# Conditioning slabs of layer 1 in feed-forward's first stage: strips on TensorE replaced by sums on VectorE and ones-products

## The chip, the cores and the metric

The kernel runs on one core of one Trainium2 chip. The metric is the device time of one execution in microseconds (us), the median of several runs.

## What is computed

A backbone of two layers over 512 latent tokens and 256 context tokens of width 1024. Layer 0 mixes tokens with HGRN2, layer 1 with a Mamba-2 scan; each ends in a SwiGLU feed-forward of hidden width 2816. Each layer is modulated by a conditioning vector (`c` for latent tokens, `c_ctx` for context tokens), six vectors of 1024 per layer and kind of token. Cut to what matters here:

```python
silu_c, silu_cc = jax.nn.silu(c), jax.nn.silu(c_ctx)[None]
mod_l = jnp.split((silu_c @ ada_w[i] + ada_b[i])[:, None], 6, axis=-1)     # layer i
mod_c = jnp.split((silu_cc @ ada_w[i] + ada_b[i])[:, None], 6, axis=-1)
...
x_lat = x_lat + g2_l * swiglu(rmsnorm(x_lat, norm_w[i, 1]) * (1 + sc2_l) + sh2_l, ffn_w_in[i], ffn_w_out[i])

def swiglu(h, w_in, w_out):
    gate, up = jnp.split(h @ w_in, 2, axis=-1)
    return (jax.nn.silu(gate) * up) @ w_out
```

## The kernel before

**Products.** Activations lie feature-major: 128 features on the partitions, tokens along the row. A weight panel is 128 output features over all input features, in `raw` (two buffers). `load_panel` (line 289, queue of SP) loads it once the panel two before has been split (`lo`). `split_hi` on ScalarE (line 295) waits for the panel's landing (`raw0`, `raw1`) and for the product two before (`pan`), and rounds it into `whi`; `split_lo` on VectorE (line 299) subtracts it from the panel into `wlo`. TensorE (PE) then makes `product`: 8 blocks of three kinds of matmul (`whi` with `hhi`, `whi` with `hlo`, `wlo` with `hhi`), each in two halves of 384 tokens, 48 matmuls (line 312), into one of the two slots of `G` in PSUM. A semaphore `took` tells that a slot was read.

**Feed-forward of layer 0** is done in two halves `hf` of the hidden width. Each half has a first stage of FH = 11 passes `i` and a second stage (`down`) of 8 panels. A pass makes the gate product and the up product of 128 hidden features (`gate_up`). `ffn_loop` is what all engines run: a loop over the passes 0 to 9 and pass 10 written out behind it, as the panels loaded ahead change there; for PE pass 0 of the first half is `begin`, a `product_pair` that runs while the norm ahead of it is still being finished.

**Orders by hand.** Each engine follows its own list; what holds it are semaphores.
- SP, per pass: gate panel, up panel, slab. One queue, in that order.
- ScalarE, per pass: `split_hi` of the next gate panel, Silu of the gate into `act0` (line 1090), the copy of the slab's rows into `mrow1` (line 1092), `split_hi` of the next up panel, `mhi` (line 1097).
- VectorE, per pass: `split_lo` of the next gate panel, `split_lo` of the next up panel, `slab_out` (line 447), `mid0` = silu(gate) times up (line 1117), `mlo` (line 1121).

**Slabs.** The modulation of layer 1 needs `silu(c) @ ada_w[1]`, 6144 columns. It is worked off beside layer 0, 256 columns (a slab, 1 MB) at a time; 20 slabs fall into feed-forward's first stage, one in each of the passes 0 to 9 of both halves. `slab_load` (line 408) brings a slab into `adaf`, of which there is one, when PE has finished the product that read the slab before. `slab_rows` (`strips`, line 421) multiplies it at the end of the gate product: for each half of 128 columns 8 matmuls with the two columns of `csil` as weights, in four strips of the array, so that the two results lie as rows in four partial sums. ScalarE copies them to `mrow1`, and `slab_turn` (line 427) at the end of the up product adds the four partial sums and turns rows to columns with two small matmuls. `slab_out` on VectorE adds the bias and writes `mods`. `csil` holds, per partition and block of 128 inputs, silu(c) and silu(c_ctx).

Of the kernel before, what the change touches and what calls it, by code (L numbers as in the profile page):

```python
# [129 lines left out]
def memory(nc):  # L130
# [34 lines left out]
    for w in ("hi", "lo"):  # L165
# [6 lines left out]
        *[(n, (P, NBLK, CH)) for n in ("att0", "att1")], ("attS", (P, NBLK, P)),  # L172
        *[(f"sin{d}", (P, NCH, P)) for d in (0, 1)], *[(f"gl{d}", (P, NCH)) for d in (0, 1)],
        ("adaw", (P, KT, SLAB)))
    at_raw = m_at["raw0"] + 4 * KT * P
    run(at_raw, ("mrow0", (P, SLAB)))

    assert run(R, ("mhi", (P, FH, T), F32R), ("x1", (P, KT, T)), ("mlo", (P, FH, T), F32R),
               ("act0", (P, T)), ("mid0", (P, T)), ("mrow1", (P, SLAB)), ("adaf", (P, KT, SLAB))) <= N
    run(m_at["xin"], *[(f"hna{i}", (P, T)) for i in (0, 1)])  # L180
    run(m_at["mlo"], ("sqb0", (P, T)), ("sqb1", (P, T)), ("sumb", (P, T)))

# [20 lines left out]
def program(nc, x, c, ctx_x, c_ctx, ada_w, ada_b, norm_w, ffn_w_in, ffn_w_out, final_norm_w, hg_w_in, hg_lb,  # L203
            hg_norm_w, hg_w_out, ssm_w_in, ssm_conv_w, ssm_conv_b, ssm_dt_bias, ssm_a_log, ssm_d, ssm_norm_w,
            ssm_w_out, out):
    with ExitStack() as ctx:
# [7 lines left out]
        x_park0 = nc.dram_tensor("x_park0", (P, KT, T), F32, kind="Internal").ap()  # L214
        y_park = [nc.dram_tensor(f"y_park_{w}", (P, (GROUPS - 1) * GT, NLAT), F32R, kind="Internal").ap() for w in ("hi", "lo")]

        names = """clear rows xin0 xin1 xin2 xin3 xin4 xin5 adain slab0 slab1 slab2 slab3 raw0 raw1 small parked0 back0 back0q mrow parked1 back1 yout yin0 yin1 yin2 outd
            ident cols tpe tdve ada arows modev afac csil lbs hi lo pan took0 took1
            x sq sqd part gat ssum stat rstd rbc hn hhi hlo
            sig lf cum dif ex kd qk vtm kdtm step cp att sf sb osq osr osn turned og0 osp_hi osp_lo  # L220
# [94 lines left out]
                                    stop=(last and k == kt - 1 and i == 2))  # L315
            return ins

        def product_end(pe, tl, ins, rows=None, turn=None, at="adaw", copied=None):
            if rows is not None:
                ins = slab_rows(pe, tl, rows, at)  # L320
            if turn is not None:
                prev = tl + (-1)
                if copied is None:
                    pe.wait_ge(took[prev.slot], prev.turn + 1)
                else:
                    pe.wait_ge(s["mrow"], copied)
                ins = slab_turn(pe, tl, turn)
            ins.then_inc(s["pan"], 1)

        def product(pe, pn, tl, rhi, rlo, kt, segs, k_base=0, first=True, last=True, need=None,  # L330
                    rows=None, turn=None, between=None, at="adaw", copied=None):
# [8 lines left out]
            product_end(pe, tl, ins, rows, turn, at, copied)  # L340
# [31 lines left out]

        SUMS_AT, SPREAD_AT = 4, 10

        def product_pair(pe, N, pn, tl, segs, rows=None, turn=None, at="adaw"):


            product_begin(pe, pn, tl)
            for e in (0, 1):
                for k in range(KT + LAG):  # L380
                    if e == 0 and k == STREAM[N] + 1:
                        sums_pe(pe, N, 1, segs)
                    if e == 0 and k == STREAM[N] + 4:
                        spread_half(pe, N, 1, segs)
                    if k < KT:
                        pe.wait_ge(s["hlo"], 16 * N + 8 * e + k + 1)
                        ins = product_block(pe, pn, tl, m["hhi"], m["hlo"], k, KT, segs, half=e, apart=False)
                    if k == KT - 1:
                        if e:
                            product_end(pe, tl, ins)  # L390
                        elif rows is not None:
                            slab_rows(pe, tl, rows, at)
# [4 lines left out]
            product_end(pe, tl + 1, ins, turn=turn)  # L397

        LAG = 3
        STREAM = {1: 3, 2: 4, 3: 2, 4: 4}  # L400
# [635 lines left out]
        def ffn_at(l, hf):  # L1036
            return At((PAN_F0, PAN_F1)[l] + hf * (2 * FH + KT)), At((PAN_F0, TIL_F1)[l] + hf * (2 * FH + KT))

        def ffn_loop(eng, gate_up, down, last, l, begin=None):


            for hf in (0, 1):
                pn, tl = ffn_at(l, hf)
                done_before = (2 * l + hf) * FH
                peel = begin is not None and hf == 0
                if peel:
                    begin(pn, tl)
                with eng.Fori(1 if peel else 0, FH - 1) as i:
                    gate_up(At(pn.c, i), At(tl.c, i), i, i + done_before, KT, hf)
                gate_up(pn + 2 * (FH - 1), tl + 2 * (FH - 1), FH - 1, FH - 1 + done_before, FH, hf)  # L1050
                pn, tl = pn + 2 * FH, tl + 2 * FH
                with eng.Fori(0, KT // 2 - 1) as i:
                    for u in (0, 1):
                        down(At(pn.c + u, i), At(tl.c + u, i), i * 2 + u, FH, hf)
                if hf:
                    last(pn, tl)
                else:
                    for j in (KT - 2, KT - 1):
                        down(pn + j, tl + j, j, KT, hf)

        def ffn_tensor(pe, l, segs):
            def gate_up(pn, tl, i, cnt, ahead, hf):
                peeled = isinstance(i, int)
                slab = l == 0 and not peeled
                product(pe, pn, tl, m["hhi"], m["hlo"], KT, segs,
                        rows=i + (SL_F0 + hf * (FH - 1)) if slab else None, at="adaf")
                product(pe, pn + 1, tl + 1, m["hhi"], m["hlo"], KT, segs,
                        turn=m["mrow1"] if slab else None)

            def begin(pn, tl):  # L1070
                slab = l == 0
                product_pair(pe, 1 + 2 * l, pn, tl, segs, rows=SL_F0 if slab else None,
                             turn=m["mrow1"] if slab else None, at="adaf")
# [9 lines left out]
            ffn_loop(pe, gate_up, down, last, l, begin)  # L1083

        def ffn_scalar(act, l, segs):
            nt = segs[-1][0] + segs[-1][1]

            def gate_up(pn, tl, i, cnt, ahead, hf):
                split_hi(act, pn + 2, ahead)
                ins = act.activation(as_halves(m["act0"][:, 0:nt], nt), g_tokens(tl.slot, nt), ACT.Silu)  # L1090
                if l == 0 and not isinstance(i, int):
                    ins = act.activation(in_row(m["mrow1"]), slab_rows_of(tl.slot), ACT.Copy)
                ins.then_inc(took[tl.slot], 1)
                split_hi(act, pn + 3, ahead)
                up = tl + 1
# [11 lines left out]
        def ffn_vector(dve, l, segs):  # L1107
            nt = segs[-1][0] + segs[-1][1]

            def gate_up(pn, tl, i, cnt, ahead, hf):  # L1110
                split_lo(dve, pn + 2, ahead)
                split_lo(dve, pn + 3, ahead)
                up = tl + 1
                dve.wait_ge(took[tl.slot], tl.turn + 1)
                if l == 0 and not isinstance(i, int):
                    slab_out(dve, up, 1, i * 2 + 2 * (SL_F0 - SL_HGO + hf * (FH - 1)))
                dve.tensor_tensor(as_halves(m["mid0"][:, 0:nt], nt), as_halves(m["act0"][:, 0:nt], nt),  # L1117
                                  g_tokens(up.slot, nt), ALU.mult)\
                    .then_inc(took[up.slot], 1)
# [2 lines left out]
                                  m["mid0"][:, 0:nt],  # L1122
                                  f32(m["mhi"][:, bass.ds(i, 1), 0:nt]).rearrange("p a t -> p (a t)"),
                                  ALU.subtract).then_inc(s["mlo"], 1)
                dve.wait_ge(s["mlo"], cnt + 1)
                if hf and isinstance(i, int):
                    no_squares(dve, 2 * l + 2, nt)

            def down(pn, tl, j, ahead, hf):
# [2 lines left out]
                if hf:  # L1132
                    add_square(dve, 2 * l + 2, j, tl.slot, 0, nt)

            def last(pn, tl):
# [4 lines left out]
            ffn_loop(dve, gate_up, down, last, l)  # L1140

        def add_gated(dve, tl, j, l, part, segs, e=None, bank=0):

# [7 lines left out]
        def ffn_sync(sp, l):  # L1151
            w_in, w_out = ffn_w_in[l], ffn_w_out[l]

            def gate_up(pn, tl, i, cnt, ahead, hf):
                load_panel(sp, pn, cols_of(w_in, i * P + hf * FH * P), KT)
                load_panel(sp, pn + 1, cols_of(w_in, i * P + (FFN + hf * FH * P)), KT)
                if l == 0 and not isinstance(i, int):
                    slab_load(sp, 1, i * SLAB + (SL_F0 - SL_HGO + hf * (FH - 1)) * SLAB, pn + (-2), to="adaf")

            def down(pn, tl, j, ahead, hf):  # L1160
                load_panel(sp, pn, cols_of(w_out[hf * FH * P:(hf + 1) * FH * P, :], j * P), FH)
# [920 lines left out]
        def _(dve):  # L2082
# [144 lines left out]
```

## Time and profile before

| | |
|---|---|
| median of 3 runs | 2178.46 us (2177.14 to 2186.66) |
| profiled execution | 2187.35 us, span 2185.6 us |
| granted TensorE clock, mean | 0.98 |
| PE, VectorE (DVE), ScalarE (ACT) busy | 96%, 50%, 38% of the span |
| feed-forward of layer 0 | about 605 to 1195 us of the span |

The span runs from the first to the last instruction of the profiled execution. Busy time is what an engine spent in instructions; a busy PE is not PE at its peak, as matmuls are pipelined. Times in rows are us from the start of the span, unless marked as ns. L312 is line 312 of the kernel. PEld is the weight load of PE, SPq a DMA issued by SP. "x32" counts records, and an f32 matmul shows as two. In a row of the timeline "[5.2 <-X]" is idle time of the engine ahead of the row and what ended it.

### The profile page before, as it was taken

To read this page: it belongs to the slowest core of one execution; us is meant where nothing else is said; L and a number is where in the kernel's file an instruction comes from. 1 tells how busy PE (TensorE), PEld (TensorE's weight loads), DVE (VectorE), ACT (ScalarE), POOL (GpSimd) and SP (SyncE) were. 2 spreads that over 40 slices of the span, in tenths; PEclk is the share of its full clock that TensorE was granted. 3 is DMA by queue.
4 is the path that set the end of the run, shared out by engine and by line. 5 is a ranking of instruction groups with operands and counts; after the bars stand their busy time and mean duration, and the time that the engine had idled before them with its cause. 6 is when DMAs were issued, how large, how long until landed. Compare 5 with 4: busy or idle time off the path is not lost.

```text
span 2185.6 us, 33798 instructions
## 1 busy us (share of the span) xinstructions
PE 2103.5 (96%) x13385; PEld 1878.7 (86%) x13400; DVE 1088.0 (50%) x1602; ACT 825.0 (38%) x1278; POOL 49.7 (2%) x78
## 2 busy tenths in 40 slices
PE   6999999999999999999999989999998999999998
PEld 4899999998989999999999877787775788888887
DVE  6655655557452222222233777777777644333334
ACT  3544433434232221122221553838383425522222
POOL 1000000000000000000000100000001000000000
PEclk8999999999999999999999899999999999999999
DMA  7422222223333322233321221121215232332331
GB/s 273 155 88 64 82 83 84 88 62 114 116 106 114 113 87 70 87 116 115 97 69 46 87 58 39 49 86 48 86 48 194 85 89 79 98 110 86 96 109 65
DMA packets 297512, 204.42 MB, mean 94 GB/s; under 512 B 5012, under 2 KB 289037, under 8 KB 295629
## 3 DMA queue, kind: packets, MB, share of 16 engines
q1 hardware_dynamic: 293965, 180.03, 27.2%
q0 software_dynamic: 3456, 23.09, 2.7%
q8 instruction: 68, 1.11, 0.2%
q14 instruction: 23, 0.19, 0.0%
HBM read 189.47 MB, written 13.63 MB: 93 GB/s over the span
## 4 chain that ended last, share of the span: by engine, by line
PE 83%; DVE 8%; ACT 5%; issue 2%; ACTq 0%; DMA 0%; SPq 0%; POOL 0%; DVEq 0%
PE G L312 70%; PE G L421 2%; ACT e L1422 1%; PE S L1547 1%; PE S L775 1%; DVE acc L1578 1%; PE S L746 1%; PE S L1543 1%; DVE wlo L299 1%; ACT whi L295 1%; DVE hlo L656 1%; DVE hn L647 1%; PE G L427 1%; PE S L1745 1%; PE S L770 1%
## 5 line engine op out<-in xcount | busy, mean ns | idle before, releaser
L312 PE MATMUL G<-hhi,whi 128*128 128x384 f32 (+2 forms) x2336 | 726.9, 369 | 31.0 <-DVE hlo L656 18.3
L312 PE MATMUL G<-hhi,wlo 128*128 128x384 f32 (+2 forms) x2336 | 680.9, 349 | 0.0
L312 PE MATMUL G<-hlo,whi 128*128 128x384 f32 (+2 forms) x2336 | 680.1, 349 | 0.0
L299 DVE TENSOR_TENSOR wlo<-raw,whi 128x1024 fp32r<-128x1024 f32 (+1 forms) x225 | 288.2, 1281 | 760.7 <-ACT whi L295 760.4
L295 ACT ACTIVATE whi<-raw 128x1024 fp32r<-128x1024 f32 (+1 forms) x225 | 249.1, 1107 | 951.3 <-PE G L312 474.6
L312 PEld LDWEIGHTS G<-hhi,whi 128*128 128x128 f32 x2336 | 422.9, 191 | 97.5 <-issue 43.0
L312 PEld LDWEIGHTS G<-hhi,wlo 128*128 128x128 f32 x2336 | 432.9, 190 | 20.0
L312 PEld LDWEIGHTS G<-hlo,whi 128*128 128x128 f32 x2336 | 433.3, 190 | 17.6
L312 PE MATMUL G<-mhi,whi 128*128 128x384 f32 (+2 forms) x550 | 165.6, 346 | 0.0
L312 PE MATMUL G<-mlo,whi 128*128 128x384 f32 (+2 forms) x550 | 165.2, 345 | 0.0
L312 PE MATMUL G<-mhi,wlo 128*128 128x384 f32 (+2 forms) x550 | 165.2, 345 | 0.0
L1578 DVE SCALAR_TENSOR_TENSOR acc<-xpad,colC,acc 128x770 f32<-128x770 f32 (+1 forms) x96 | 93.7, 976 | 32.6 <-ACT acc L1454 25.3
L312 PEld LDWEIGHTS G<-mhi,whi 128*128 128x128 f32 x550 | 101.2, 188 | 6.2
L312 PEld LDWEIGHTS G<-mlo,whi 128*128 128x128 f32 x550 | 101.2, 188 | 6.0
L312 PEld LDWEIGHTS G<-mhi,wlo 128*128 128x128 f32 x550 | 101.2, 188 | 5.9
L627 POOL TENSOR_TENSOR rstd<-stat,mhalf 128x6 f32<-128x6 f32 (+3 forms) x21 | 27.7, 1317 | 2002.0 <-DVE stat L622 2002.0
L1422 ACT ACTIVATE e<-S,shiftT 128x128 f32<-128x128 f32 x256 | 69.7, 391 | 8.5 <-PE S L1734 8.0
L1097 ACT ACTIVATE mhi<-mid 128x768 f32 (+3 forms) x44 | 32.5, 739 | 95.8 <-DVE mid L1117 95.8
L1148 DVE SCALAR_TENSOR_TENSOR x<-G,mods,x 128x384 f32 (+7 forms) x99 | 49.2, 534 | 20.1 <-PE G L312 18.5
L1121 DVE TENSOR_TENSOR mlo<-mid,mhi 128x768 f32 (+3 forms) x44 | 36.3, 826 | 44.2 <-ACT mhi L1097 44.2
L928 DVE SCALAR_TENSOR_TENSOR sin<-sin,gl,S 128x128 f32<-128x128 f32 x160 | 54.9, 348 | 6.7 <-PE S L746 1.6
L580 ACT ACTIVATE hhi<-hn,mods 128x128 fp32r<-128x128 f32 (+2 forms) x64 | 30.2, 504 | 45.4 <-DVE hn L647 45.4
(288 smaller groups left out, 2085.3 us busy)
## 6 DMA issues: line engine op xcount, KB each, us to landing
raw<-in_ffn_w_in_dram SPq DMA_DIRECT2D x88, 512.0 KB, 3.7
raw<-in_ffn_w_out_dram SPq DMA_DIRECT2D x32, 704.0 KB, 4.5
raw<-in_ssm_w_in_dram SPq DMA_DIRECT2D x41, 512.0 KB, 3.8
raw<-in_hg_w_in_dram SPq DMA_DIRECT2D x40, 512.0 KB, 3.7
adaw<-in_ada_w_dram SPq DMA_DIRECT2D x20, 1024.0 KB, 5.2
adaf<-in_ada_w_dram SPq DMA_DIRECT2D x20, 1024.0 KB, 5.0
raw<-in_ssm_w_out_dram SPq DMA_DIRECT2D x16, 512.0 KB, 3.9
ada<-in_ada_w_dram SPq DMA_DIRECT2D x2, 2048.0 KB, 13.3
```

Source lines behind the costliest of these rows:

```text
L295: act.activation(whi[pn.slot][:, 0:kt, :], raw[pn.slot][:, 0:kt, :], ACT.Copy).then_inc(s["hi"], 1)
L299: dve.tensor_tensor(wlo[pn.slot][:, 0:kt, :], raw[pn.slot][:, 0:kt, :], f32(whi[pn.slot][:, 0:kt, :]), ALU.subtract).then_inc(s["lo"], 1)
L312: ins = pe.matmul(G[:, tl.slot, g0:g0 + n], w[pn.slot][:, k, :], r[:, k_base + k, t0:t0 + n], start=(first and k == 0 and i == 0), stop=(l ...
L421: ins = pe.matmul(to[o:o + 2, :], m["csil"][:, k, :], w[:, k, :], start=(k < STRIPS), stop=(k >= KT - STRIPS))
L580: ins = act.activation(m["hhi"][:, k, t0:t0 + n], hn_of(N, v)[:, t0:t0 + n], ACT.Identity, bias=mod(l, 3 * i, k, g))
L627: pool.tensor_tensor(m["rstd"][:, b0:b1], m["stat"][:, b0:b1], m["mhalf"][:, b0:b1], ALU.pow)\
L928: dve.scalar_tensor_tensor(to, sin[d][:, cc, :], gl[d][:, cc:cc + 1], new, ALU.mult, ALU.add).then_inc(own, 1)
L1097: act.activation(m["mhi"][:, bass.ds(i, 1), 0:nt].rearrange("p a t -> p (a t)"), m["mid0"][:, 0:nt], ACT.Copy).then_inc(s["mhi"], 1)
L1121: dve.tensor_tensor(m["mlo"][:, bass.ds(i, 1), 0:nt].rearrange("p a t -> p (a t)"), m["mid0"][:, 0:nt], f32(m["mhi"][:, bass.ds(i, 1), 0:n ...
L1148: ins = dve.scalar_tensor_tensor(xj, G[:, tl.slot, g0:g0 + n], gate, xj, ALU.mult, ALU.add)
L1422: ins = act.activation(block(m[f"e{d}{r}"][:, :], b), block(S[:, d, :], b), ACT.Exp, bias=m["shiftT"][:, b, bass.ds(q * HPG + (d * NH + hh ...
L1578: dve.scalar_tensor_tensor(m["acc"][:, 0:n], xpad[ci % 2][:, k:k + n], m["colC"][:, bass.ds(conv_tile(kind, i, g) + k * CONV_TILES, 1)], m ...
```

## The change

The slabs of this stage are no longer multiplied on PE in strips. `slab_sums` on VectorE forms, for each of the two conditioning columns, the sum over the 8 blocks of slab block times that block's scalar per partition (`asum0`, `asum1`, 128x256 each): 16 operations, the first of each chain a tensor_scalar, the others scalar_tensor_tensor, each counted in a new semaphore `asumd` and each waiting for the one before it in its chain. It stands last in VectorE's list of a pass (passes 0 to 9), behind `mlo`, and waits for the slab and for the pass's up product. One pass later, at the end of the up product, `slab_columns_of` sums over the partitions with four matmuls against a column of ones, straight into the place where `slab_out` reads. `slab_rows`, ScalarE's copy and `slab_turn` are gone from this stage, and so are the slab's parts of `product_pair`.

`slab_load` now waits until the sums of the slab before are complete; for the first slab it waits for `tick`, a memset that VectorE does behind the norm. Pass 0 of the second half is written out ahead of the loop on PE, and pass 0 of both halves on VectorE (`alone`).

The diff, cut:

```diff
+    run(m_at["sq0"], *[(f"asum{c}", (P, SLAB)) for c in (0, 1)], ("tick", (P, 1)))
...
-        def product_end(pe, tl, ins, rows=None, turn=None, at="adaw", copied=None):
+        def product_end(pe, tl, ins, rows=None, turn=None, at="adaw", copied=None, sums=None):
...
+            if sums is not None:
+                ins = slab_columns_of(pe, tl, sums)
             ins.then_inc(s["pan"], 1)
...
-        def product_pair(pe, N, pn, tl, segs, rows=None, turn=None, at="adaw"):
+        def product_pair(pe, N, pn, tl, segs):
...
+        def slab_sums(dve, a, pn):
+            dve.wait_ge(s["adain"], (a + SL_F0) * 16 + 16)
+            dve.wait_ge(s["pan"], pn.n + 1)
+            for k in range(KT):
+                for c_ in (0, 1):
+                    total, w, f = m[f"asum{c_}"][:, :], m["adaf"][:, k, :], m["csil"][:, k, c_:c_ + 1]
+                    if k == 0:
+                        ins = dve.tensor_scalar(total, w, f, None, ALU.mult)
+                    else:
+                        dve.wait_ge(s["asumd"], a * (2 * KT) + (2 * (k - 1) + c_ + 2))
+                        ins = dve.scalar_tensor_tensor(total, w, f, total, ALU.mult, ALU.add)
+                    ins.then_inc(s["asumd"], 1)
+
+        def slab_columns_of(pe, tl, a):
+            pe.wait_ge(s["asumd"], a * (2 * KT) + (2 * KT + 1))
+            for b in (0, 1):
+                for c_ in (0, 1):
+                    ins = pe.matmul(spare(tl.slot, 0)[:, 2 * b + c_:2 * b + c_ + 1], block(m[f"asum{c_}"][:, :], b),
+                                    ones[:, :], start=True, stop=True)
+            return ins
...
-        def ffn_loop(eng, gate_up, down, last, l, begin=None):
+        def ffn_loop(eng, gate_up, down, last, l, begin=None, alone=False):
...
-                peel = begin is not None and hf == 0
-                if peel:
+                peel = alone or begin is not None and hf == 0
+                if begin is not None and hf == 0:
                     begin(pn, tl)
+                elif peel:
+                    gate_up(pn, tl, 0, done_before, KT, hf)
...
         def ffn_tensor(pe, l, segs):
             def gate_up(pn, tl, i, cnt, ahead, hf):
-                peeled = isinstance(i, int)
-                slab = l == 0 and not peeled
-                product(pe, pn, tl, m["hhi"], m["hlo"], KT, segs,
-                        rows=i + (SL_F0 + hf * (FH - 1)) if slab else None, at="adaf")
+                slab = l == 0 and not (isinstance(i, int) and i == 0)
+                product(pe, pn, tl, m["hhi"], m["hlo"], KT, segs)
                 product(pe, pn + 1, tl + 1, m["hhi"], m["hlo"], KT, segs,
-                        turn=m["mrow1"] if slab else None)
+                        sums=i + (hf * (FH - 1) - 1) if slab else None)
...
                 ins = act.activation(as_halves(m["act0"][:, 0:nt], nt), g_tokens(tl.slot, nt), ACT.Silu)
-                if l == 0 and not isinstance(i, int):
-                    ins = act.activation(in_row(m["mrow1"]), slab_rows_of(tl.slot), ACT.Copy)
...
                 dve.wait_ge(took[tl.slot], tl.turn + 1)
-                if l == 0 and not isinstance(i, int):
-                    slab_out(dve, up, 1, i * 2 + 2 * (SL_F0 - SL_HGO + hf * (FH - 1)))
+                if l == 0 and not first:
+                    slab_out(dve, up, 1, (i + (SL_F0 - SL_HGO + hf * (FH - 1) - 1)) * 2)
...
+                if l == 0 and not last:
+                    slab_sums(dve, i + hf * (FH - 1), pn + 1)
                 dve.wait_ge(s["mlo"], cnt + 1)
...
                 load_panel(sp, pn, cols_of(w_in, i * P + hf * FH * P), KT)
                 load_panel(sp, pn + 1, cols_of(w_in, i * P + (FFN + hf * FH * P)), KT)
                 if l == 0 and not isinstance(i, int):
-                    slab_load(sp, 1, i * SLAB + (SL_F0 - SL_HGO + hf * (FH - 1)) * SLAB, pn + (-2), to="adaf")
+                    a = i + hf * (FH - 1)
+                    sp.wait_ge(s["asumd"], a * (2 * KT) + 1)
+                    slab_load(sp, 1, a * SLAB + (SL_F0 - SL_HGO) * SLAB, pn + (-2), to="adaf")
...
             norm_dve(dve, m["x1"], 1, SEGS, 0, 1, lambda v: ended_dve(dve, 1, SEGS, 0, 2, True, v, slab=KT - 2))
+            dve.memset(m["tick"][:, :], 0.0).then_inc(s["asumd"], 1)
             ffn_vector(dve, 0, SEGS)
```

## Rows read from the trace of the kernel before

**Rows 1.** The page, busy time of each engine: us, share, instructions.

```profile
PE 2103.5 (96%) x13385; PEld 1878.7 (86%) x13400; DVE 1088.0 (50%) x1602; ACT 825.0 (38%) x1278; POOL 49.7 (2%) x78
```

**Rows 2.** The chain that ended last, whole span: start, length, piece.

```profile
722.82 8.52 PE G L312 x48
731.68 8.43 PE G L312 x48
...
804.80 116.59 PE G L312 x672
```

**Rows 3.** Timeline of one pass, all engines: start, length, engine, line, operation.

```profile
722.75 0.62 PE L312 MATMUL G<-hhi,whi 128*128 128x384 f32 x2
722.88 1.06 ACT L295 ACTIVATE whi<-raw 128x1024 fp32r<-128x1024 f32 x1 [5.23 <-PE G L421]
723.02 0.37 SPq L408 DMA_DIRECT2D adaf<-in_ada_w_dram  x1
...
723.98 1.23 DVE L299 TENSOR_TENSOR wlo<-raw,whi 128x1024 fp32r<-128x1024 f32 x1 [5.20 <-ACT whi L295]
...
724.54 0.37 ACT L1092 ACTIVATE mrow<-G 128x256 f32<-128x256 f32 x1
...
725.37 9.20 SPq L289 DMA_DIRECT2D raw<-in_ffn_w_in_dram  x2
...
731.54 0.59 PE L312 MATMUL G<-hhi,whi 128*128 128x384 f32 x2
731.72 1.06 ACT L295 ACTIVATE whi<-raw 128x1024 fp32r<-128x1024 f32 x1 [6.80 <-PE G L427]
...
736.10 0.96 DVE L1121 TENSOR_TENSOR mlo<-mid,mhi 128x768 f32 x1 [1.13 <-ACT mhi L1097]
...
749.82 0.59 PE L312 MATMUL G<-hhi,whi 128*128 128x384 f32 x2
```

**Rows 4.** VectorE: one line's durations (ns min/median/max), then two timeline rows.

```profile
L656 DVE SCALAR_TENSOR_TENSOR hlo<-hn,mods,hhi x64: 344/480/620, 608.5 to 1816.0; 128x256 fp32r<-128x256 f32 x32, 128x384 fp32r<-128x384 f32 x16, 128x128 fp32r<-128x128 f32 x16
...
626.32 0.75 DVE L656 SCALAR_TENSOR_TENSOR hlo<-hn,mods,hhi 128x128 fp32r<-128x128 f32 x2 [0.22 <-ACT hhi L580]
...
108.92 2.65 DVE L928 SCALAR_TENSOR_TENSOR sin<-sin,gl,S 128x128 f32<-128x128 f32 x7
```

**Rows 5.** DMA issues: slabs of the page, then one panel and one slab.

```profile
adaf<-in_ada_w_dram SPq DMA_DIRECT2D x20, 1024.0 KB, 5.0
...
L289 SPq DMA_DIRECT2D raw<-in_hg_w_in_dram x1: 368/368/368, 155.9 to 155.9; - x1
DMA to landing us min/median/max: 3.7/3.7/3.7
...
L408 SPq DMA_DIRECT2D adaw<-in_ada_w_dram x1: 582/582/582, 156.3 to 156.3; - x1
DMA to landing us min/median/max: 6.2/6.2/6.2
```

**Rows 6.** Timeline at the end of the norm and of the first pair.

```profile
635.88 0.75 DVE L656 SCALAR_TENSOR_TENSOR hlo<-hn,mods,hhi 128x128 fp32r<-128x128 f32 x2 [0.21 <-ACT hhi L580]
...
637.59 1.06 ACT L295 ACTIVATE whi<-raw 128x1024 fp32r<-128x1024 f32 x1 [1.75 <-PE G L312]
...
640.14 0.59 PE L312 MATMUL G<-hhi,whi 128*128 128x384 f32 x2
```

**Rows 7.** Timeline of PE at the sums of the norm, and the matmul behind them.

```profile
601.40 0.77 PE L592 MATMUL S<-ones,sumb 128*128 128x1 f32 x6
602.03 0.42 PE L312 MATMUL G<-hhi,whi 128*128 128x384 f32 x1
```

**Rows 8.** One gap of PE (timeline), then 1 us windows behind it, PEclk granted.

```profile
1320.50 1.00 PE L312 MATMUL G<-hhi,whi 128*128 128x384 f32 x2 [2.84 <-DVE wlo L299]
...
1321.00:1322.00 1.00, 1.00 (x5) 1.00 (x4) 1.00 (x1) 0.00 (x0) 0.00 (x0) 0.50 0.27 44
...
1324.00:1325.00 1.00, 1.00 (x8) 1.00 (x7) 0.86 (x2) 0.00 (x0) 0.00 (x0) 1.00 0.70 182
```

More of the change, by code:

```diff
@@ L178, in memory @@
     assert run(R, ("mhi", (P, FH, T), F32R), ("x1", (P, KT, T)), ("mlo", (P, FH, T), F32R),
-               ("act0", (P, T)), ("mid0", (P, T)), ("mrow1", (P, SLAB)), ("adaf", (P, KT, SLAB))) <= N
+               ("act0", (P, T)), ("mid0", (P, T)), ("adaf", (P, KT, SLAB))) <= N
     run(m_at["xin"], *[(f"hna{i}", (P, T)) for i in (0, 1)])
@@ L215, in program @@
         y_park = [nc.dram_tensor(f"y_park_{w}", (P, (GROUPS - 1) * GT, NLAT), F32R, kind="Internal").ap() for w in ("hi", "lo")]
-        names = """clear rows xin0 xin1 xin2 xin3 xin4 xin5 adain slab0 slab1 slab2 slab3 raw0 raw1 small parked0 back0 back0q mrow parked1 back1 yout yin0 yin1 yin2 outd
+        names = """clear rows xin0 xin1 xin2 xin3 xin4 xin5 adain slab0 slab1 slab2 slab3 raw0 raw1 small parked0 back0 back0q mrow asum asumd parked1 back1 yout yin0 yin1 yin2 outd
             ident cols tpe tdve ada arows modev afac csil lbs hi lo pan took0 took1
@@ L327, in product_end @@
                 ins = slab_turn(pe, tl, turn)
+            if sums is not None:
+                ins = slab_columns_of(pe, tl, sums)
             ins.then_inc(s["pan"], 1)
         def product(pe, pn, tl, rhi, rlo, kt, segs, k_base=0, first=True, last=True, need=None,
-                    rows=None, turn=None, between=None, at="adaw", copied=None):
+                    rows=None, turn=None, between=None, at="adaw", copied=None, sums=None):
             product_begin(pe, pn, tl, first)
@@ L339, in product @@
                     between(k)
-            product_end(pe, tl, ins, rows, turn, at, copied)
+            product_end(pe, tl, ins, rows, turn, at, copied, sums)
         def product_ending(pe, N, pns, tls, rhi, rlo, kt, segs, need, k_base=(0, 0), rows=None, turn=None, used=None):
@@ L390, in product_pair @@
                             product_end(pe, tl, ins)
-                        elif rows is not None:
-                            slab_rows(pe, tl, rows, at)
                     if k == LAG and e == 0:
@@ L396, in product_pair @@
                         ins = product_block(pe, pn + 1, tl + 1, m["hhi"], m["hlo"], k - LAG, KT, segs, half=e, apart=False)
-            product_end(pe, tl + 1, ins, turn=turn)
+            product_end(pe, tl + 1, ins)
         LAG = 3
@@ L1062, in gate_up @@
             def gate_up(pn, tl, i, cnt, ahead, hf):
-                peeled = isinstance(i, int)
-                slab = l == 0 and not peeled
-                product(pe, pn, tl, m["hhi"], m["hlo"], KT, segs,
-                        rows=i + (SL_F0 + hf * (FH - 1)) if slab else None, at="adaf")
+                slab = l == 0 and not (isinstance(i, int) and i == 0)
+                product(pe, pn, tl, m["hhi"], m["hlo"], KT, segs)
                 product(pe, pn + 1, tl + 1, m["hhi"], m["hlo"], KT, segs,
-                        turn=m["mrow1"] if slab else None)
+                        sums=i + (hf * (FH - 1) - 1) if slab else None)
             def begin(pn, tl):
-                slab = l == 0
-                product_pair(pe, 1 + 2 * l, pn, tl, segs, rows=SL_F0 if slab else None,
-                             turn=m["mrow1"] if slab else None, at="adaf")
+                product_pair(pe, 1 + 2 * l, pn, tl, segs)
             def down(pn, tl, j, ahead, hf):
@@ L1081, in last @@
                                need=lambda i, k: pe.wait_ge(s["mlo"], (2 * l + 2) * FH))
-            ffn_loop(pe, gate_up, down, last, l, begin)
+            ffn_loop(pe, gate_up, down, last, l, begin, alone=l == 0)
         def ffn_scalar(act, l, segs):
@@ L1110, in gate_up @@
             def gate_up(pn, tl, i, cnt, ahead, hf):
+                first, last = isinstance(i, int) and i == 0, isinstance(i, int) and i == FH - 1
                 split_lo(dve, pn + 2, ahead)
@@ L1124, in gate_up @@
                                   ALU.subtract).then_inc(s["mlo"], 1)
+                if l == 0 and not last:
+                    slab_sums(dve, i + hf * (FH - 1), pn + 1)
                 dve.wait_ge(s["mlo"], cnt + 1)
-                if hf and isinstance(i, int):
+                if hf and last:
                     no_squares(dve, 2 * l + 2, nt)
@@ L1133, in down, with ended @@
                     add_square(dve, 2 * l + 2, j, tl.slot, 0, nt)
-            def last(pn, tl):
+            def ended(pn, tl):
                 if l == 0:
@@ L1138, in last @@
                 ending_dve(dve, 2 * l + 2, segs, l, 5, l == 0)
-            ffn_loop(dve, gate_up, down, last, l)
+            ffn_loop(dve, gate_up, down, ended, l, alone=l == 0)
         def add_gated(dve, tl, j, l, part, segs, e=None, bank=0):
```

## The prediction

> **What bounds the kernel now.** I read the page's busy table first: PE is busy for 96% of the span, VectorE for half, ScalarE for 38% [rows 1]. So time is won only by taking work off PE, and lost wherever PE is made to wait. The chain that ended last says the same of feed-forward's first stage: it is one product after another, 48 matmuls each, 8.52 us for a gate panel and 8.43 us for an up panel, and it carries no DMA, ScalarE or VectorE piece of any length [rows 2]. Where no slab work lies between products, 14 of them take 116.59 us, 8.33 us each, 16.66 us for a pair [rows 2].
>
> Then I read the timeline of one pass (gate i, up i, the load of slab i+1), because the change moves work between engines and the order of each queue decides who waits. Up begins at 722.75, the next gate at 731.54 and the gate after that at 749.82: a pass is 18.28 us [rows 3]. So the slab's strips, its turn and their bubbles cost 18.28 - 16.66 = 1.62 us of PE per pass. What the reader should take from these rows is the order on SP. The slab load goes out 0.27 us after the strips end (723.02), since it waits only for PE to have read the old slab. The gate panel for two products later is *behind it in the same queue* and goes out at 725.37, when `split_lo` has freed its buffer [rows 3]. Nobody waits for either.
>
> **What leaves and what comes on PE.** Twenty times 1.62 us of strips and turns go. Twenty ones-products come, four matmuls each against a 128x128 block. The nearest row is the sums of the norm: three such matmuls (six records) stand in the stream from 601.40 to 602.03, 0.63 us [rows 7], so four are 0.84 us. PE's own pass becomes 16.66 + 0.84 = 17.50 us, 0.78 us less, and if nothing else changed the 20 slabs would give about 15 us. ScalarE loses 20 copies of 128x256, which nothing waited for. The peeled first passes hold the same instructions as the loop's, so I cost them at nothing.
>
> **The sums on VectorE.** Sixteen operations of 128x256 f32, in two chains that take turns, each waiting for the one two before it. A scalar_tensor_tensor of 128x256 takes 0.48 us (the median form of the row), and a pair of 128x128 (0.34) and 128x256 takes 0.75 us rather than 0.82, so operations that don't depend on their neighbour start about 0.08 us before it ends: 0.40 us from start to start [rows 4]. Seven that each need the one before take 2.65 us, 0.384 us from start to start for a duration of 0.348 [rows 4], so a full dependence would cost 0.48 + 0.036 = 0.516 us. Two chains in turn are nearer to the first. I take 15 x 0.40 + 0.48 = 6.5 us, and 8.2 us as the upper bound.
> The Trainium skill, VectorE: DVE Perf Modes, The DRAIN you can't avoid, says that a VectorE operation does not start until the one before it has emptied the pipe; by that the sums take 16 x 0.48 = 7.7 us and the total below grows by some 22 us, but the overlapping pairs of rows 4 disagree with it.
>
> VectorE itself has room: `mlo` starts at 736.10 for 0.96 us, and there is nothing until the next split [rows 3]. So the sums are hidden from VectorE's point of view. What is not hidden is who waits for them.
>
> **The wait that is added.** SP may load slab i+1 only when the sums of slab i are complete, because there is one `adaf`. Before, that load waited for strips that end with gate i. Now it waits for sums that come after up i has ended and after everything else in VectorE's list. Queued behind that wait on SP are the panels of gate i+2 and up i+2, whose buffers are free much earlier. For the gate panel wait `split_hi`, behind it on ScalarE the Silu and the next `split_hi`, `split_lo`, and PE. That closes a ring in which PE has no part:
> - `split_hi` of a gate panel to `split_hi` of the up panel, with the Silu between: 1.66 us (722.88 to 724.54, where the copy stood) [rows 3].
> - from there through `split_lo`, slab_out, `mid`, `mhi` and `mlo` to the first sum: 736.10 - 731.72 = 4.38, and 0.88 of `mlo`: 5.26 us [rows 3].
> - the sums: 6.48 us.
> - SP's reaction: 0.16 us (`split_lo` ends 725.21, panel issued 725.37) [rows 3].
> - the slab and behind it the panel, landed. A slab alone lands in 5.0 us [rows 5]. Both at once the trace shows in the other order only: panel issued at 155.9, slab at 156.3, the first landed after 3.7 and the second after 6.2 us, so 1.5 MB are in 6.6 us after the first issue, and the first was not disturbed by the second [rows 5]. I take 6.6 us. Lower bound 5.0 us (with the slab), upper 5.0 + 3.7 = 8.7 us (only after it).
> - ScalarE's reaction, 0.13 us (722.75 to 722.88) [rows 3].
>
> Sum: 1.66 + 5.26 + 6.48 + 0.16 + 6.60 + 0.13 = 20.29 us. That is longer than PE's 17.50 us and longer than the old 18.28 us. So the stage is paced by this ring: PE idles some 2.8 us per pass ahead of each gate panel, waiting for `split_lo`.
> The Trainium skill, DMA: Bandwidth & Descriptors, Rules for kernel authors, advises to issue a DMA early and to wait on its semaphore late, so that its fixed cost is overlapped; this change issues two panels late because of a slab ahead of them, and before it the trace agrees with the advice (no wait for a panel in the pass).
>
> **First panels.** Slab 0 now waits for `tick`, behind the norm in VectorE's list: the last `hlo` ends at 636.63 [rows 6], slab out at about 636.85, panel of gate 1 in at 643.45, its `split_hi` at 643.58 instead of 637.59, and PE starts gate 1 another 2.46 us later (`split_hi` start to `split_lo` end is 722.88 to 725.21, and 0.13), at 646.04 instead of 640.14: +5.9 us [rows 3, 6].
>
> **The sum.** First half: `split_hi` of gate 10 at 643.58 + 9 x 20.29 = 826.19, PE at 828.65; before, 640.14 + 9 x 18.28 = 804.66. That is +24.0, and +0.84 for the ones-product of the last panel: +24.8 us. Second half: its first pass has no slab work (-1.62); slab 10 is loaded without a wait, so the first late panel is gate 2, whose PE start is 0.18 + 5.26 + 6.48 + 0.16 + 6.60 + 0.13 + 2.46 = 21.27 us after gate 1's, and eight rings of 20.29 follow: 183.6 against 9 x 18.28 = 164.5. That is +19.1 - 1.62 + 0.84 = +18.3 us. Down and everything later is untouched. Together +43.1 us: 2187.35 (the profiled execution, span 2185.6 and 1.75 around it) becomes 2230.5. That execution is 8.9 us above the median of the runs shown, so on the median it is 2178.46 + 43.1 = 2221.6 us.
>
> **Clock.** PE's new gaps are as long as one that cost clock before: after 2.84 us of idling, up to 1320.5, the granted clock stood at 0.50, 1.2 GHz, and was back at 1.00 by 1324, after about 3 us [rows 8]. Half of 3 us lost makes PE's pass 19.05 us, still within the ring, so I add nothing.
>
> **Rivals.**
> 1. *The sums run one after another* (0.516 us each): the ring is 22.0 us, +1.74 on 18 of them, 2253 us. For it: each operation carries a wait. Against: the wait is for the operation two before.
> 2. *The panel lands with the slab*: ring 18.7 us, -1.6 on 19, 2191 us. For it: half a megabyte more is little beside 5.0 us. Against: 6.6 us in rows 5.
> 3. *The clock falls for long* after each gap, by 4 to 5 us of work: PE's pass is then up to 22 us, ring and PE take turns, some 0.9 us more per pass, 2238 us. The profile shows 3 us after the nearest gap.
> 4. *No panel is late* (the other side). The place is SP's order, the point where it decides is a ring of 17.50 us: the sums would have to take 3.7 us, 0.23 us an operation. Then each pass gains 0.78 us: with the first panel still 5.9 us late the total is -8 us, 2170 us, and if `tick` holds nothing either, -15 us, 2164 us. For it: VectorE is idle half the time. Against: no row shows a 128x256 operation near 0.23 us.
>
> **How the numbers follow.** A measurement of this kernel tells about 0.5% from no change, 10.9 us. My own case (ring 19.3 to 21.6 us) 0.64; rival 1 0.13; rival 2 0.08, half of it within 0.5%; rival 3 0.06; the panel only after the slab (8.7 us, 2262 us) 0.03, left out of the range; rival 4 0.06, half below and half within. Faster 0.03, same 0.07, slower 0.90. The likeliest time is 2222 us; the range runs from rival 2 to rival 1 with 2 us of rounding, 2191 to 2255 us.
>
> **What would show it.** In the profile after: PE idle before gate panels until `wlo`, 18 times some 2.8 us (less where the clock has fallen), passes of about 20.3 us; `split_hi` of gate panels waiting for the DMA of `raw`; slab and panel issued back to back at the end of the sums, which start 5.4 us after up ends and last 6.5 us; L421 gone from this stage and a ones-product of 0.84 us in its place. It is wrong if SP issues the gate panel before the slab, or if the panel lands well under 6 us after the slab's issue.

## The result and the profile after

The changed kernel takes 2229.91 us (median of 4 runs, 2223.24 to 2235.13) against 2177.99 us (4 runs): a ratio of 1.0224, 95% interval 1.0203 to 1.0245. By that ratio it is 48.8 us slower, by the two medians 51.9; 43.1 were forecast. The profiled execution took 2235.13 us (span 2233.2), 47.8 more than the profiled one before.

The page first: span, busy time of each engine, and the chain that ended last, by engine and by line. They answer to [rows 1] and [rows 2].

```profile
span 2233.2 us, 33267 instructions
...
PE 2112.5 (95%) x12825; PEld 1895.5 (85%) x12840; DVE 1209.2 (54%) x1923; ACT 818.4 (37%) x1258; POOL 49.8 (2%) x78
...
PE 75%; DVE 10%; ACT 7%; issue 4%; DMA 3%; SPq 1%; ACTq 0%; DVEq 0%; POOL 0%
```

Strips and turns are gone (560 fewer matmul records), and yet PE's busy time rose by 9 us. Less work and more busy time means that the same matmuls ran longer, so the clock is to be looked at as well as the waits. VectorE has 121 us more to do. In the chain PE has 75% of the span (83% before), and DMA has 3% (0% before).

Next the waits from 640 to 1150 us, where the changed stage lies (what waited, for what: total us, times, longest us).

```profile
ACT whi L296 <- DMA raw<-in_ffn_w_in_dram: 260.5, 19, 14.4
...
PE G L313 <- DVE wlo L300: 34.9, 10, 6.4
PEld G L313 <- ACT act L1112: 32.6, 9, 6.8
ACT whi L296 <- PE G L454: 16.7, 10, 7.0
```

Nineteen times ScalarE's `split_hi` waits for a panel to land: ten gate panels of the first half, nine of the second, as the ring of the forecast has it. PE, however, shows a gap only ten times, not some eighteen. What lies between shows in a timeline of two passes in a row (start, length, engine, line; L296 is `split_hi`, L300 `split_lo`, L409 the slab load, L290 the panel load, L454 the ones-products). It answers to [rows 3].

```profile
684.31 1.06 ACT L296 ACTIVATE whi<-raw 128x1024 fp32r<-128x1024 f32 x1 [14.08 <-DMA raw<-in_ffn_w_in_dram]
...
685.96 1.05 ACT L296 ACTIVATE whi<-raw 128x1024 fp32r<-128x1024 f32 x1
...
686.76 1.00 PE L313 MATMUL G<-hhi,whi 128*128 128x384 f32 x2 [3.22 <-DVE wlo L300]
...
690.33 0.96 DVE L1142 TENSOR_TENSOR mlo<-mid,mhi 128x768 f32 x1 [1.13 <-ACT mhi L1117]
...
691.20 0.61 DVE L444 TENSOR_SCALAR asum<-adaf,csil 128x256 f32<-128x256 f32 x2
...
691.73 5.63 DVE L447 SCALAR_TENSOR_TENSOR asum<-adaf,csil,asum 128x256 f32<-128x256 f32 x14
...
697.53 0.37 SPq L409 DMA_DIRECT2D adaf<-in_ada_w_dram  x1
...
698.44 1.59 SPq L290 DMA_DIRECT2D raw<-in_ffn_w_in_dram  x2
...
704.27 1.06 ACT L296 ACTIVATE whi<-raw 128x1024 fp32r<-128x1024 f32 x1 [14.10 <-DMA raw<-in_ffn_w_in_dram]
...
705.94 0.95 PE L454 MATMUL G<-ones,asum 128*128 128x1 f32 x8
...
706.75 0.60 PE L313 MATMUL G<-hhi,whi 128*128 128x384 f32 x2
...
706.93 1.06 ACT L296 ACTIVATE whi<-raw 128x1024 fp32r<-128x1024 f32 x1 [0.90 <-PE G L454]
```

From one gate panel's `split_hi` to the next, 684.31 to 704.27, is the ring, 19.96 us: 1.65 to the up panel's `split_hi`, 5.24 to the first sum, 6.16 of sums (691.20 to 697.36), 0.17 to the slab's issue, and 6.74 from there to the next `split_hi`. In the next pass the gate panel is in at 704.27, but PE is *still in the product before*. The up panel's `split_hi` has to wait for that product and its ones-product, until 706.93 instead of 705.92. That pass is 20.90 us (the others of its kind 20.8 to 21.3).

Why PE is late there shows in windows of 2 us behind its gap (PE, PEld, DVE, ACT, POOL busy, granted clock, DMA share, GB/s).

```profile
686.00:688.00 2.00, 1.24 (x4) 1.25 (x5) 1.58 (x2) 1.01 (x2) 0.00 (x0) 0.50 0.00 0
688.00:690.00 2.00, 2.00 (x8) 2.00 (x7) 1.20 (x3) 0.68 (x1) 0.00 (x0) 0.50 0.00 0
690.00:692.00 2.00, 2.00 (x7) 2.00 (x7) 1.67 (x4) 0.17 (x1) 0.00 (x0) 0.50 0.00 0
692.00:694.00 2.00, 2.00 (x13) 2.00 (x13) 2.00 (x6) 0.00 (x0) 0.00 (x0) 0.99 0.00 0
```

Behind the gap of 3.22 us the clock stands at 0.50 (1.2 GHz) until about 692. PE needs 20.1 us for the pass, 686.76 to 706.89 (end of the ones-products), where it needs 17.57 at full clock. So the passes alternate. One begins with a gap, and its product is slow; the next has no gap, as PE comes late itself, and its product is fast; PE is then early again and meets the next gap. Eight passes of the first half take 163.93 us (663.03 to 826.96), eight of the second 164.41 (973.68 to 1138.09): 20.5 us each.

The first panel of the stage, in the timeline (`tick` is L2181); it answers to [rows 6].

```profile
636.38 0.06 DVE L2181 MEMSET tick<- 128x1 f32 x1
...
636.63 0.37 SPq L409 DMA_DIRECT2D adaf<-in_ada_w_dram  x1
...
637.54 1.76 SPq L290 DMA_DIRECT2D raw<-in_ffn_w_in_dram  x2
...
643.46 1.06 ACT L296 ACTIVATE whi<-raw 128x1024 fp32r<-128x1024 f32 x1 [7.81 <-DMA raw<-in_ffn_w_in_dram]
...
645.90 1.00 PE L313 MATMUL G<-hhi,whi 128*128 128x384 f32 x2 [6.45 <-DVE wlo L300]
```

PE starts gate 1 at 645.90; 646.04 was forecast, 640.14 it was before.

### The profile page after: what moved, and what is told of

Same layout as the page of the kernel before. It is cut to its first block, busy times and chain, and to the rows that moved or that the text cites. A ratio compares the mean times of both kernels' runs of the same rounds, so it can differ in the third digit from the quotient of the medians.

```text
span 2233.2 us, 33267 instructions
## 1 busy us (share of the span) xinstructions
PE 2112.5 (95%) x12825; PEld 1895.5 (85%) x12840; DVE 1209.2 (54%) x1923; ACT 818.4 (37%) x1258; POOL 49.8 (2%) x78
## 4 chain that ended last, share of the span: by engine, by line
PE 75%; DVE 10%; ACT 7%; issue 4%; DMA 3%; SPq 1%; ACTq 0%; DVEq 0%; POOL 0%
PE G L313 62%; DMA raw<-in_ffn_w_in_dram 3%; ACT whi L296 2%; DVE wlo L300 2%; ACT e L1447 1%; PE S L799 1%; DVE acc L1603 1%; DVE asum L447 1%; PE S L1572 1%; PE S L770 1%; PE S L1568 1%; PE G L422 1%; DVE hlo L680 1%; DVE hn L671 1%; DMA adalo<-in_ada_w_dram 1%
## 5 line engine op out<-in xcount | busy, mean ns | idle before, releaser
L313 PE MATMUL G<-hhi,whi 128*128 128x384 f32 (+2 forms) x2336 | 734.5, 373 | 66.9 <-DVE wlo L300 41.8
L313 PE MATMUL G<-hlo,whi 128*128 128x384 f32 (+2 forms) x2336 | 688.5, 353 | 0.0
L300 DVE TENSOR_TENSOR wlo<-raw,whi 128x1024 fp32r<-128x1024 f32 (+1 forms) x225 | 288.2, 1281 | 687.4 <-ACT whi L296 687.1
L296 ACT ACTIVATE whi<-raw 128x1024 fp32r<-128x1024 f32 (+1 forms) x225 | 249.0, 1107 | 1004.8 <-PE G L313 478.1
L313 PEld LDWEIGHTS G<-hhi,whi 128*128 128x128 f32 x2336 | 431.3, 194 | 131.5 <-issue 39.2
L313 PEld LDWEIGHTS G<-hhi,wlo 128*128 128x128 f32 x2336 | 439.6, 193 | 20.2
L313 PEld LDWEIGHTS G<-hlo,whi 128*128 128x128 f32 x2336 | 440.6, 194 | 17.3
L447 DVE SCALAR_TENSOR_TENSOR asum<-adaf,csil,asum 128x256 f32<-128x256 f32 x280 | 112.5, 478 | 0.0
L1142 DVE TENSOR_TENSOR mlo<-mid,mhi 128x512 f32 (+3 forms) x44 | 36.3, 825 | 44.0 <-ACT mhi L1117 44.0
```

Of the source, the lines that this page charges most:

```text
L296: act.activation(whi[pn.slot][:, 0:kt, :], raw[pn.slot][:, 0:kt, :], ACT.Copy).then_inc(s["hi"], 1)
L300: dve.tensor_tensor(wlo[pn.slot][:, 0:kt, :], raw[pn.slot][:, 0:kt, :], f32(whi[pn.slot][:, 0:kt, :]), ALU.subtract).then_inc(s["lo"], 1)
L313: ins = pe.matmul(G[:, tl.slot, g0:g0 + n], w[pn.slot][:, k, :], r[:, k_base + k, t0:t0 + n], start=(first and k == 0 and i == 0), stop=(l ...
L447: ins = dve.scalar_tensor_tensor(total, w, f, total, ALU.mult, ALU.add)
L1142: dve.tensor_tensor(m["mlo"][:, bass.ds(i, 1), 0:nt].rearrange("p a t -> p (a t)"), m["mid0"][:, 0:nt], f32(m["mhi"][:, bass.ds(i, 1), 0:n ...
```

## The experiments

All start from the changed kernel. Ratios are against the kernel before, run on the same chip beside them. The theory under test is the ring: slab i+1 waits for the sums of slab i, and the gate panel waits behind it on SP. The rivals are the work that came (the sums on VectorE, the ones-products on PE) as the cause, and PE's clock.

**1. The slab one pass later in SP's queue.** Same sums, same ones-products, same DMAs. Each slab goes out behind the panels of the pass after, so that the sums that it waits for are done when SP comes to it.

```diff
-                if l == 0 and not isinstance(i, int):
-                    a = i + hf * (FH - 1)
+                if l == 0 and not (isinstance(i, int) and i == 0):
+                    a = i + (hf * (FH - 1) - 1)
...
-            ffn_loop(sp, gate_up, down, last, l)
+            ffn_loop(sp, gate_up, down, last, l, alone=l == 0)
```

> The changed kernel, but SP issues slab i behind the panels of pass i+1 instead of ahead of them; same wait, same sums, same one slab buffer. If the time is lost because panels queue behind the slab's wait, no panel is late, passes take PE's own 17.6 us and the total is 2178 - 0.8 - 18 x 0.71 - 1.6 + 2 x 0.9 = about 2165 us (ratio 0.994). If the time is lost to the sums themselves (VectorE beside PE, memory shared) or to the ones-products, it stays near 2230 us.

Measured: 2169.1 us (6 runs, 2168.01 to 2173.22) against 2182.59 (11 runs), ratio 0.9942 (0.9928 to 0.9957): faster than the changed kernel, and by 0.6% faster than the kernel before. The chain from 660 to 720 us holds nothing but products:

```profile
670.95 16.78 PE G L313 x96
687.73 0.79 PE G L454 x8
688.52 16.78 PE G L313 x96
705.30 0.79 PE G L454 x8
```

A pass is 17.57 us, 0.71 less than the 18.28 of [rows 3]. For 20 slabs that is 14.2 us, and 12.7 is what the ratio gives. So it isn't the work that came: the same 16 operations per slab stand in VectorE's list, and nobody waits for them.

```profile
640.38 0.61 DVE L444 TENSOR_SCALAR asum<-adaf,csil 128x256 f32<-128x256 f32 x2
640.90 5.62 DVE L447 SCALAR_TENSOR_TENSOR asum<-adaf,csil,asum 128x256 f32<-128x256 f32 x14
646.45 1.22 DVE L300 TENSOR_TENSOR wlo<-raw,whi 128x1024 fp32r<-128x1024 f32 x1
646.70 0.37 SPq L409 DMA_DIRECT2D adaf<-in_ada_w_dram  x1
```

Here `split_lo` stands right behind the sums (646.45), in the place that they delay, and PE still doesn't wait. What made the kernel slower is the order on SP. The windows of 640 to 800 us, first the changed kernel and then this one:

```profile
640.00:800.00 160.00, 144.50 (x793) 144.27 (x794) 82.99 (x167) 28.83 (x32) 0.00 (x0) 0.91 0.32 101
```

```profile
640.00:800.00 160.00, 160.00 (x949) 160.00 (x948) 94.04 (x193) 32.98 (x36) 0.00 (x0) 1.00 0.40 122
```

In the changed kernel PE is idle for 15.5 of 160 us, at a mean clock of 0.91; here it is never idle, at 1.00.

**2. Half as many sums again.** Eight more operations behind the sixteen, which the next slab load waits for as well. Their results are used by nothing.

```diff
+            for k in range(KT // 2):
+                for c_ in (0, 1):
+                    dve.wait_ge(s["asumd"], a * (3 * KT) + (2 * (KT + k - 1) + c_ + 2))
+                    dve.scalar_tensor_tensor(m[f"more{c_}"][:, :], m["adaf"][:, k, :], m["csil"][:, k, c_:c_ + 1],
+                                             m[f"asum{c_}"][:, :], ALU.mult, ALU.add).then_inc(s["asumd"], 1)
...
-                    sp.wait_ge(s["asumd"], a * (2 * KT) + 1)
+                    sp.wait_ge(s["asumd"], a * (3 * KT) + 1)
```

> The changed kernel with 24 instead of 16 operations per slab on VectorE ahead of the release of the slab buffer; the 8 extra results are not used. If the ring through the sums sets the pass, it grows by 8 x 0.39 = 3.1 us to 23.1 us and the total by some 48 us to 2278 us. If VectorE's work is hidden and something else paces the stage, the total stays at 2230 us.

Measured: 2281.65 us (2277.87 to 2282.86), ratio 1.045 (1.043 to 1.047). In the timeline the eight take 3.25 us, and from one `split_lo` of a gate panel (L301) to the next is 23.07 us:

```profile
664.42 1.23 DVE L301 TENSOR_TENSOR wlo<-raw,whi 128x1024 fp32r<-128x1024 f32 x1 [7.97 <-ACT whi L297]
...
676.30 3.25 DVE L453 SCALAR_TENSOR_TENSOR more<-adaf,csil,asum 128x256 f32<-128x256 f32 x8
...
679.73 0.37 SPq L410 DMA_DIRECT2D adaf<-in_ada_w_dram  x1
```

19.96 and some 3.2 for the eight operations are 23.1: the sums' length goes into the ring in full. PE's share of the pass, 20.1 us even at the lower clock, no longer counts in it.

**3. Four times the ones-products.** A ring in which PE has no part should not notice more work on PE.

```diff
-            for b in (0, 1):
+            for b in (0, 1) * 4:
```

> The changed kernel with the four ones-matmuls of each slab done four times (same results), some 1.6 us more PE work per pass. If PE idles in the ring and the long gaps cost clock, which makes PE late in every second pass, shorter gaps keep the clock at 2.4 GHz, all passes take the ring's 20.0 us, and the total falls by about 5 us to 2225 us although PE does more. If PE's work is on the path, it grows by 20 x 1.6 = 32 us to 2262 us. If the clock plays no part, it stays within 3 us of 2230 us.

Measured: 2277.09 us (2276.33 to 2279.34), ratio 1.0434 (1.0415 to 1.0453). None of the three expectations holds. The timeline and the windows of 2 us show why:

```profile
664.14 4.69 PE L454 MATMUL G<-ones,asum 128*128 128x1 f32 x32
...
668.87 1.06 ACT L296 ACTIVATE whi<-raw 128x1024 fp32r<-128x1024 f32 x1 [4.08 <-PE G L454]
```

```profile
664.00:666.00 2.00, 2.00 (x20) 2.00 (x18) 1.23 (x1) 0.78 (x2) 0.00 (x0) 1.00 0.00 1
666.00:668.00 2.00, 2.00 (x13) 2.00 (x14) 0.00 (x0) 0.00 (x0) 0.00 (x0) 0.62 0.00 0
668.00:670.00 2.00, 2.00 (x8) 2.00 (x9) 0.04 (x1) 1.06 (x1) 0.00 (x0) 0.50 0.00 0
670.00:672.00 2.00, 2.00 (x7) 2.00 (x7) 2.00 (x3) 0.00 (x0) 0.00 (x0) 0.50 0.00 0
```

Sixteen ones-products in a row take 4.69 us rather than four times 0.91, and the granted clock falls to 0.50 during and behind them, though PE has no gap there. The up panel's `split_hi` waits 4.08 us for them. So this edit made PE's pass longer than the ring, and it says nothing about how much room PE had. It was also longer than planned: where the clock stayed at 1.00 the sixteen took 3.63 us, 2.7 more than the 0.91 of four and not 1.6, and no fall of the clock followed them there.

```profile
821.63 3.63 PE L454 MATMUL G<-ones,asum 128*128 128x1 f32 x32
```

What it leaves is that the lower clock is on the path once PE's pass is long enough.

**4. `tick` ahead of the norm.** Slab 0 then goes out some 30 us sooner.

```diff
-            norm_dve(dve, m["x1"], 1, SEGS, 0, 1, lambda v: ended_dve(dve, 1, SEGS, 0, 2, True, v, slab=KT - 2))
             dve.memset(m["tick"][:, :], 0.0).then_inc(s["asumd"], 1)
+            norm_dve(dve, m["x1"], 1, SEGS, 0, 1, lambda v: ended_dve(dve, 1, SEGS, 0, 2, True, v, slab=KT - 2))
```

> The changed kernel with the tick set ahead of the norm instead of behind it. If the first slab's wait holds the first panel, gate 1 starts at 639.3 instead of 645.9 us, the late panel is then gate 2 as in the second half, PE starts it at about 660.3 instead of 665.5 us, and the total is 5 us less, 2225 us. If the first wait is hidden by the norm, nothing changes: 2230 us.

Measured: 2220.65 us (2207.37 to 2225.24), ratio 1.0162 (1.013 to 1.0194). That is 9.3 us less than the changed kernel by the medians and 13.5 by the ratios, where 5 were expected. In the timeline the slab goes out at 606.40, gate 1 is not late, and the first late panel is that of gate 2:

```profile
606.40 0.37 SPq L409 DMA_DIRECT2D adaf<-in_ada_w_dram  x1
...
636.47 0.61 PE L313 MATMUL G<-hhi,whi 128*128 128x384 f32 x2 [0.41 <-DVE wlo L300]
...
654.33 1.06 ACT L296 ACTIVATE whi<-raw 128x1024 fp32r<-128x1024 f32 x1 [14.08 <-DMA raw<-in_ffn_w_in_dram]
```

Gate 1 starts 9.43 us sooner than in the changed kernel. The last `hlo` of the norm starts at 632.28 there and at 635.68 in the changed kernel, 3.40 us of the 9.43 (in this execution PE's granted clock was lower for a shorter time in the norm). The other 6.03 us are `tick`'s; 5.9 were forecast. In the rest of the first half the passes alternate as before (654.33, 674.26, 695.73, 715.52).

So the total holds more than `tick`'s share, and the second half shows what. There six passes in a row take 119.43 us (968.01 to 1087.44, from `split_hi` to `split_hi`), 19.9 each, close to the ring's 19.96, though PE has no other work than in the changed kernel. The clock fell in this stretch too, but for a shorter time: behind a gap of 3.14 us (970.46) it was back at 1.00 by 974, behind one of 2.37 us (1010.31) by 1015, and behind one of 2.40 us (1050.27) it stayed there. Only behind the last, of 2.11 us (1070.08), it stood at 0.50 until 1076, and the pass after that one took 21.32 us. Below are the timeline at the last two gaps, then windows of 1 us behind the first.

```profile
1050.27 0.61 PE L313 MATMUL G<-hhi,whi 128*128 128x384 f32 x2 [2.40 <-DVE wlo L300]
...
1070.08 1.00 PE L313 MATMUL G<-hhi,whi 128*128 128x384 f32 x2 [2.11 <-DVE wlo L300]
...
972.00:973.00 1.00, 1.00 (x5) 1.00 (x4) 0.90 (x2) 0.00 (x0) 0.00 (x0) 0.50 0.00 0
...
974.00:975.00 1.00, 1.00 (x8) 1.00 (x7) 0.97 (x2) 0.00 (x0) 0.00 (x0) 1.00 0.00 0
```

**5. More work on PE, to shorten its gaps.** Ten more matmuls of 384 tokens at the head of each up product that has a ones-product, repeats of the first kind; the block is started anew behind them.

```diff
+            for _ in range(5 if sums is not None else 0):
+                for g0, t0, w_ in halves(segs):
+                    pe.matmul(G[:, tl.slot, g0:g0 + w_], whi[pn.slot][:, 0, :], rhi[:, 0, t0:t0 + w_], start=True, stop=True)
```

> The changed kernel, with the first block's first kind of matmul (two of 128x384) done five times more at the head of each up product that ends in ones-products; the results are the same. PE has 10 x 0.174 = 1.7 us more to do in 20 passes. If PE idles in a ring of 20.0 us and gaps of 3.2 us cost clock, which makes PE late in every second pass, the gaps shrink to some 1.5 us or less, the clock stays at 1.00, every pass takes 20.0 us, and the total is about 5 us under the changed kernel (ratio to before 1.020). If PE's work is on the path, it is 35 us above it (1.038). If the clock plays no part, only the last passes' 3.4 us show (1.024).

Measured: 2231.94 us (2223.41 to 2243.41) against 2181.07, ratio 1.0241 (1.0196 to 1.0286). The total excludes that PE's work is paid for, but not either of the other two. The trace says more. From 704 us on the gaps of the first half are short; below two rows of the timeline and the windows' row of 640 to 800 us:

```profile
728.39 0.61 PE L313 MATMUL G<-hhi,whi 128*128 128x384 f32 x2 [1.41 <-DVE wlo L300]
...
748.33 0.61 PE L313 MATMUL G<-hhi,whi 128*128 128x384 f32 x2 [0.52 <-DVE wlo L300]
```

```profile
640.00:800.00 160.00, 151.18 (x864) 150.79 (x865) 83.24 (x167) 28.89 (x32) 0.00 (x0) 0.97 0.31 97
```

The mean clock of 640 to 800 us is 0.97, not 0.91. Five passes from 725.94 to 826.54 take 100.6 us, 20.12 each, and none is of the 21 us kind, though PE does 1.7 us *more* in each. So in the stretch where the clock stayed up, the ring sets the pass, close to its 19.96 us (in two of the five ScalarE still waited for PE ahead of the up panel's `split_hi`, 0.22 and 0.25 us). But the gap of 6.23 us ahead of gate 1 cost clock as before, so did one of 1.54 us (686.65), and so did two short ones of the second half, of 1.01 (1037.72) and 1.34 us, one of which this row of the timeline shows by its 1.00 us for two matmuls (0.61 above):

```profile
1079.35 1.00 PE L313 MATMUL G<-hhi,whi 128*128 128x384 f32 x2 [1.34 <-DVE wlo L300]
```

Each of those two was followed by a pass of 21.8 us or more (1055.09 to 1076.90 and 1096.61 to 1118.47, from `split_hi` to `split_hi`), and the total doesn't show the gain of the others.

**6. The order of experiment 1 with the 24 operations of experiment 2.** The edit is both diffs.

> The kernel with the slab behind the next panels (e1_order), with 24 instead of 16 operations per slab; the 8 extra results are not used. If VectorE's sums are covered wherever no panel queues behind them, 9.3 us of sums still end some 2 us ahead of the last moment for the next gate panel's split, and the total stays within 3 us of e1_order (ratio 0.994 to 0.996). If the sums cost by themselves, it grows by as much as the same operations cost in e2_24ops, some 45 us (1.015).

Measured: 2169.46 us (2168.44 to 2170.75) against 2181.07, ratio 0.9954 (0.9937 to 0.9971). With eight operations more it is no slower than experiment 1, and a product with its ones-products is again 16.78 and 0.79 us in the chain; with the slab ahead of the panels the same eight cost 52 us (2281.65 against 2229.91). The price of VectorE's operations is set by SP's order, not by VectorE.

## Why the prediction was right, and which terms were off

**The ring** was right in its place and its parts. Experiment 1 breaks it at SP and keeps all else, experiment 2 lengthens it. Term by term, forecast and measured: `split_hi` to `split_hi` 1.66 and 1.65; to the first sum 5.26 and 5.24; the sums 6.48 and 6.16; SP's reaction 0.16 and 0.17; slab and panel landed and ScalarE's reaction 6.73 and 6.74. Together 20.29 and 19.96 us.

**The sums** were mis-sized by 0.32 us: I gave the first operations the length of the others, but a tensor_scalar of 128x256 takes 0.347 us on average and a scalar_tensor_tensor 0.478. That those start 0.40 us apart held: 14 of them in 5.63 us. This rules out rival 1 (0.516 us each). The Trainium skill, VectorE: DVE Perf Modes, The DRAIN you can't avoid, says that the next operation does not start until the pipe is empty, which the prediction turned into 7.7 us, and also that one that is not held starts earlier. For two chains in turn the trace agrees with the second: starts 0.40 us apart at a duration of 0.478.

**Slab and panel.** The panel went out 0.9 us after the slab, not 0.4 as in [rows 5], and landed 5.7 us after its own issue, 6.6 after the slab's, as forecast: rival 2 (5.0) is out, and so is a panel that comes only after the slab (8.7). The size is right by luck: the panel went out 0.5 us later than in those rows, and landed 0.5 us quicker than the second load there (6.2).

**Ones-products** cost 0.91 us (17.57 less 16.66), 0.84 was forecast.

**The step that failed** is "Half of 3 us lost makes PE's pass 19.05 us, still within the ring, so I add nothing." Behind the gap the clock stayed at 0.50 not for 3 us, as in [rows 8], but for over 5 (686.76 to about 692). PE's pass became 20.1 us, beyond the ring. The ring has less room for it than its length, besides: PE starts 2.45 us after the gate panel's `split_hi`, and the next up panel's `split_hi` must not wait for it, so 19.96 - 2.45 + 1.65 = 19.2 us are free. The rest, 0.9 to 1.0 us, delays that `split_hi`. This is the mechanism of rival 3, but in every second pass alone, since the pass behind a late one has no gap. By the alternation the mean pass is 20.5 us, 0.5 above the ring: 18 passes make that some 10 us, against 6 us by which I had the ring too long. Experiment 5 shows the other side: in the stretch where the clock stayed at 1.00 the pass was 20.1 us, with more work on PE. And in the second half of experiment 4, where the clock was back within some 3 us or did not fall, the passes were 19.9 us: with the fall as short as forecast the step holds. What failed in it is the time that the clock stays low.

**The sum** by stretches. First panel +5.9 forecast, +5.8 measured. First half +24.8 and +25.9 (the down stage's sixth panel is split at 893.24, before at 867.34). Second half +18.3 and +22.4: gate 10 starts 1.4 us later than forecast, and its pass, the last, runs behind a gap of 3.23 us and takes 20.2 us instead of 17.57, with nothing behind it to hide the 2.7. Together +48.3 at the end of the stage, against +43.1. That the first half came out so close is luck: the ring forecast too long and the clock put at nothing nearly cancel there.

**The other side** (rival 4) asked for a ring below 17.5 us and named 2164 us if the first panel isn't late either. No run made the sums that short; the order on SP took the ring off PE's path without it (experiment 1, 2169.1). The same order explains experiment 6: what stands ahead of a wait in a queue may be long, as long as nothing urgent stands behind it.

What stays open: why the gaps of 3.2 us here were followed by a longer fall of the clock than the 2.84 us in [rows 8], and why in experiment 5 a gap of 1.43 us (977.24) left it at 1.00 while one of 1.34 us (1079.35) did not, and in experiment 4 one of 2.40 us did while one of 2.11 us did not. By these rows the length of the gap alone doesn't decide it.

## What to carry to other kernels

When work moves to an idle engine, ask which queue waits for its *end*, and what else stands behind that wait: here 6.2 us of hidden sums made each of 19 panels late, and issuing one load a place later in the same queue turned 2.2% lost into 0.6% won. The Trainium skill, DMA: Bandwidth & Descriptors, Rules for kernel authors, says to issue a DMA early and wait for it late; the two orders of this kernel agree, with 19 waits for a late panel in the one and none in the other. They also show that in a shared queue a load with a late wait belongs behind the urgent ones. And where a new gap on TensorE is forecast, cost the clock behind it as work that is slower, and put that against the slack of the next wait rather than against the length of the pass.

## What was not expected of the hardware

Three things. The granted clock stood at 0.50 for over 5 us behind gaps of 3.2 us; behind ones of 0.5 to 1.5 us (experiment 5) it mostly stayed at 1.00, but fell three times. It also fell without any gap, during and behind a run of sixteen one-column ones-products (experiment 3), though not each time: the run took 4.69 us where the clock fell within it and 3.63 where it stayed; four of them in the stream add 0.91. And a panel issued 0.9 us behind a slab on the same queue landed 5.7 us after its issue, only 1.5 us after the slab.
